# Transposes moved from TensorE to the DMA queue in a two-layer gated DeltaNet and GLA trunk

**Trace summary.** One profiled execution on the slowest core, in us unless ns is written; L12 is line 12 of the kernel. 1 busy time (PEld: TensorE's weight loads), 2 busy tenths in 40 slices (PEclk: granted clock), 3 DMA queues, 4 the chain that ended last, 5 costly groups with the idle time before them and its releaser, 6 DMA issues.

```text
span 1230.2 us, 50392 instructions; the slowest of 8 cores (1212.3 to 1230.2 us)
## 1 busy us (share of the span) xinstructions
PE 1111.0 (90%) x19824; PEld 814.6 (66%) x19824; DVE 682.2 (55%) x1546; ACT 668.0 (54%) x1909; POOL 557.7 (45%) x875
## 2 busy tenths in 40 slices
PE   3679999999999999988989999999999999999873
PEld 2567676767777776666757777677777767676441
DVE  0124555566665646655555655646666565656554
ACT  1336555556655565555545655566465655555542
POOL 9534354445544444543535544454545345444222
PEclk9789999999999999989989999999999999999886
DMA  9996011111011111167154121111111011111100
GB/s 123 153 167 89 11 45 46 39 44 46 11 46 45 45 46 40 43 79 113 45 89 95 25 67 45 45 45 45 38 35 39 19 37 37 36 37 37 37 37 35
DMA packets 38292, 66.32 MB, mean 54 GB/s; under 512 B 6800, under 2 KB 25264, under 8 KB 38064
## 3 DMA queue, kind: packets, MB, share of 16 engines
q0 software_dynamic: 27552, 27.38, 16.8%
q1 hardware_dynamic: 10512, 35.72, 8.1%
HBM read 73.69 MB, written 16.78 MB: 74 GB/s over the span
## 4 chain that ended last, share of the span: by engine, by line
PE 60%; DVE 13%; issue 11%; ACT 10%; POOL 3%; DMA 2%; DVEq 0%; ACTq 0%; POOLq 0%
PE A L518 39%; PE I L518 12%; DMA w<-w_in 2%; PE P L518 2%; DVE V L1025 2%; DVE og L1028 2%; PE RO L518 2%; ACT L866 2%; ACT og L866 1%; PE A L853 1%; ACT ET L866 1%; DVE gB L1135 1%; PE TB L812 1%; DVE S L1028 1%; PE RA L518 1%
## 5 line engine op out<-in xcount | busy, mean ns | idle before, releaser
L518 PE MATMUL A<-xT,w 128*128 128x256 bf16 (+1 forms) x2176 | 278.8, 277 | 20.6 <-DMA w<-w_in 12.2
L518 PEld LDWEIGHTS A<-xT,w 128*128 128x128 bf16 (+1 forms) x2176 | 201.0, 99 | 58.0 <-issue 29.6
L518 PE MATMUL A<-w,xT 128*128 128x512 bf16 (+1 forms) x1024 | 197.6, 331 | 5.1 <-POOL w L336 3.7
L288 POOL TENSOR_TENSOR dgw<-ident,convw 128x1024 fp32r<-128x1024 f32 x96 | 182.0, 1895 | 0.0
L518 PEld LDWEIGHTS A<-w,xT 128*128 128x128 bf16 x1024 | 80.8, 98 | 80.6 <-issue 11.3
L518 PE MATMUL A<-raw,dgw 128*128 128x256 f32 x768 | 117.4, 296 | 12.6 <-issue 7.3
L518 PE MATMUL A<-w,oT 128*128 128x512 bf16 x512 | 125.3, 389 | 3.4 <-ACT oT L866 2.4
L518 PE MATMUL I<-V 32*32 32x32 f32 (+1 forms) x7168 | 102.3, 203 | 26.0 <-DVE V L1025 14.3
L518 PEld LDWEIGHTS I<-V 32*32 32x32 f32 x7168 | 87.8, 108 | 46.8 <-issue 41.3
L518 PEld LDWEIGHTS A<-raw,dgw 128*128 128x128 f32 x768 | 100.1, 194 | 19.5 <-issue 18.0
L1028 DVE SCALAR_TENSOR_TENSOR xr<-xr,A 128x512 f32<-128x512 f32 x64 | 44.0, 688 | 110.4 <-PE A L518 110.4
(11 more groups left out here) (179 smaller groups left out, 2392.2 us busy)
## 6 DMA issues: line engine op xcount, KB each, us to landing
xr<-x SPq DMA_DIRECT2D x32, 512.0 KB, 3.8
w<-w_in POOLq DMA_DIRECT2D x14, 1024.0 KB, 24.0
xa<-x POOLq DMA_DIRECT2D x32, 256.0 KB, 4.1
x<-xr SPq DMA_DIRECT2D x16, 512.0 KB, 2.8
y<-xr SPq DMA_DIRECT2D x16, 512.0 KB, 2.6
w<-w_out POOLq DMA_DIRECT2D x4, 1024.0 KB, 39.1
lng<-ln_g SPq DMA_DIRECT2D x2, 512.0 KB, 8.6
lnb<-ln_b SPq DMA_DIRECT2D x2, 512.0 KB, 11.1
```

Source lines behind the costliest of these rows:

```text
L288: return e.tensor_tensor(out=out, in0=in0, in1=in1, op=op)
L518: return e.matmul(out, lhsT=lhsT, rhs=rhs, start=start, stop=stop)
```

**Timings so far.**

| | us |
|---|---|
| median of 3 runs (lowest to highest) | 1226.88 (1226.58 to 1227.98) |
| time of the profiled execution | 1231.72 |
| its span, slowest core | 1230.2 |
| PE busy | 1111.0 (90%) |
| DVE busy | 682.2 (55%) |
| ACT busy | 668.0 (54%) |
| POOL busy | 557.7 (45%) |
| kG of the 32 chunks written, first and last | 68.3 and 1178.2 |

**Reference program.**

```python
D_MODEL = 1024; BATCH = 8; SEQ = 2048; DEPTH = 2
...
def hybrid_layer(x, w_in, conv_w, dn_a_log, dn_dt_bias, gla_gate_w2, gla_gate_b,
                 dn_norm_g, gla_norm_g, w_out, ln_g, ln_b):
    proj = jnp.einsum("btd,de->bte", x, w_in)              # 1024 -> 3608 columns
    (dn_q, dn_k, dn_v, dn_z, dn_b, dn_a,
     g_q, g_k, g_v, g_z, g_r) = _split(proj, IN_SIZES)
    ...                                                    # conv over 4 steps, silu, l2norm of q and k
    o_dn = gated_delta_rule_chunked(q, k, v, g, beta)      # 4 heads, 128 x 128 state
    o_dn = head_rms_norm(o_dn, dn_norm_g) * jax.nn.silu(dn_z)
    ...
    o_gla = gla_chunked(gq, gk, gv, log_f)                 # 4 heads, 64 x 128 state
    o_gla = head_rms_norm(o_gla, gla_norm_g) * jax.nn.silu(g_z)
    o = jnp.concatenate([o_dn, o_gla], axis=-1)
    y = jnp.einsum("bte,ed->btd", o, w_out)
    return layer_norm(DEEPNORM_ALPHA * x + y, ln_g, ln_b)

def reference(x, ...):
    h = x
    for l in range(DEPTH):
        h = hybrid_layer(h, ...)
    return h
```

**Change tried.** The x tiles from the fifth chunk on, and all k, v, kh and og tiles, are transposed by DMA on the SP queue (26 DMAs of 128 x 128 bf16 a step), straight into SBUF. The output projection runs one step later and stands where Z and ZG stood; these two stand where it was. The norm weights, until now applied as oT was evacuated, are multiplied into the rows of w_out by VectorE once a layer. The bank TB becomes a third bank A. The host lays each slab out so that every partition reads one row of 16 KB, and w8 and w2 likewise.

```diff
     out = 2 <= it <= NU + 1
...
     use("PJ1", a1)
-    use("Z", a2)
+    use("OP0", out)
     use("CV0", a1)
     use("PJ2", a1)
     use("CV1", a1)
-    use("ZG", a2)
+    use("OP1", out)
     use("PJ3", a1)
     use("CV2", a1 and even)
-    use("OP0", out)
+    use("Z", a2)
     use("CV3", a1 and even)
-    use("OP1", out)
+    use("ZG", a2)
     use("GR", a1 and even)
-    use("XT", it <= NU - 5)
+    use("XT", it < 0)
...
-        A = [ps("A0"), ps("A1")]
+        A = [ps("A0"), ps("A1"), ps("A2")]
...
-        TB = ps("TB")
...
+            def turn(out, in_, sem):
+                e.dma_start(out=out, in_=in_, transpose=True).then_inc(S[sem], 16)
+
+            def turn_x(x):
+
+                if x >= 6:
+                    e.wait_ge(*x_turned(x - 2))
+                    e.wait_ge(*a_filled("ZG", x - 6))
+                e.wait_ge(S["xa_in%d" % (x % 4)], 16 * (x // 4 + 1))
+                for kc in range(KC):
+                    turn(xT[:, (x // 2) % 3, kc, chunk_sl(x)], xa[:, x % 4, kc * 128:(kc + 1) * 128], "xT_in%d" % (x % 2))
+
+            def turn_k(c):
+                e.wait_ge(*a_read("CV1", 2 * (c // 2) - 2))
+                if c:
+                    e.wait_ge(S["kvp_ready"], c)
+                for h in range(4):
+                    turn(kt[:, h, :], kT[:, (c // 2) % 2, h, chunk_sl(c)], "kt_in")
+
+            def turn_v(c):
+                e.wait_ge(*a_read("CV1", 2 * (c // 2) - 1))
+                for h in range(4):
+                    turn(vt[:, h, :], vT[:, (c // 2) % 2, h, chunk_sl(c)], "vt_in")
+
+            def turn_kh(c):
+                e.wait_ge(*a_read("PJ3", 2 * (c // 2) - 1))
+                if c:
+                    e.wait_ge(S["kv_filled"], ktok_count(c) - 1)
+                for pr in range(2):
+                    turn(ktok[:, pr * 128:(pr + 1) * 128], kh[:, (c // 2) % 2, pr, chunk_sl(c)], "ktok_in")
+
+            def turn_o(c):
+                e.wait_ge(S["ogD_ready"], c + 1)
+                e.wait_ge(S["ogG_ready"], c + 1)
+                if c:
+                    e.wait_ge(*a_filled("OP1", c + 1))
+                for h in range(8):
+                    turn(oT[:, h, :], og[:, h, :], "oT_in")
...
+            for it in range(-1, LAST + 1):
+                n, r, q = it, it - 1, it - 2
+                if it + 5 < NU:
+                    turn_x(it + 5)
+                if n + 1 < NU:
+                    turn_k(n + 1)
+                if 0 <= r + 1 < NU and (r + 1) % NCH < NCH - 1:
+                    turn_kh(r + 1)
+                if n + 1 < NU:
+                    turn_v(n + 1)
+                if 0 <= r < NU:
+                    turn_o(r)
+                if 0 <= q < NU:
...
+                    e.wait_ge(S["ln_done"], q + 1)
+                    e.dma_start(out=dst[c * 128:(c + 1) * 128, :], in_=xr[:, q % 2, :]).then_inc(S["stored%d" % (q % 2)], 16)
...
             def load_w(l, s):
...
+                e.dma_start(out=w_slab(l, s), in_=w_d[l, s]).then_inc(w_in[(NSLAB * l + s) % NSLOT], 16)
...
+            def out_proj(it, half):
+                q = it - 2
+                l = layer(q)
+                name = "OP%d" % half
+                bank = a_bank(name, it)
+                e.wait_ge(S["oT_in"], 16 * 8 * (q + 1))
+                e.wait_ge(S["wo_ready"], 2 * l + half + 1)
+                a_free(name, it)
...
+            def scale_wo(l):
...
+                    for g in range(2):
+                        ws = w_slab(l, WO0_ + half)[:, 4 * g:4 * g + 4, :]
+                        ins = e.tensor_scalar(out=ws, in0=ws, scalar1=gain[:, g, l:l + 1], scalar2=None, op0=ALU.mult)
+                    ins.then_inc(S["wo_ready"], 1)
...
+        "w_slabs": f(np.stack(slabs, axis=1)),
+        "w8_t": f(w8.transpose(1, 0, 2, 3)),
```

More of the change, by code:

```diff
@@ L53, in a_order @@
     a2 = 0 <= it < NU
-    out = 1 <= it <= NU
+    out = 2 <= it <= NU + 1
     names = []
@@ L95, in build @@
     x_d = din("x", [T, D])
-    w_in_d = din("w_in", [DEPTH, D, D_IN])
+    w_d = din("w_slabs", [DEPTH, NSLAB, 128, KC, 512])
+    w8_d = din("w8_t", [128, DEPTH, KC, 24])
     conv_d = din("conv_wt", [128, DEPTH, 12, 4])
@@ L143, in build @@
         Ms = LL[0:64]
-        TT = sb("TT", [128, 2, 4, 128], BF16)
+        TT = sb("TT", [128, 4, 128], BF16)
         kG = sb("kG", [128, 4, 128], BF16)
         kdec = sb("kdec", [128, 2, 4, 128], BF16)
-        vp = sb("vp", [128, 2, 4, 128], BF16)
+        vp = sb("vp", [128, 4, 128], BF16)
         attn = sb("attn", [128, 2, 4, 128], BF16)
-        wT = sb("wT", [128, 2, 4, 128], BF16)
+        wT = sb("wT", [128, 4, 128], BF16)
         zb = sb("zb", [128, 4, 128], BF16)
@@ L158, in build @@
         ktok = sb("ktok", [128, 256], BF16)
+        kt = sb("kt", [128, 4, 128], BF16)
+        vt = sb("vt", [128, 4, 128], BF16)
         R32 = sb("R32", [128, 2, 128])
@@ L231, in a_bank, with x_turned, ktok_count @@
         def a_bank(name, it):
-            return A[A_USE[name, it] % 2]
+            return A[A_USE[name, it] % 3]
         def a_filled(name, it):
             k = A_USE[name, it]
-            return S["a%d_filled" % (k % 2)], k // 2 + 1
+            return S["a%d_filled" % (k % 3)], k // 3 + 1
         def a_read(name, it):
             k = A_USE[name, it]
-            return S["a%d_read" % (k % 2)], k // 2 + 1
+            return S["a%d_read" % (k % 3)], k // 3 + 1
         def a_sem(name, it, what):
-            return S["a%d_%s" % (A_USE[name, it] % 2, what)]
+            return S["a%d_%s" % (A_USE[name, it] % 3, what)]
+        def x_turned(x):
+            if x < 4:
+                return a_read("XT", x - 4)
+            return S["xT_in%d" % (x % 2)], 16 * KC * ((x - 4) // 2 + 1)
+        def ktok_count(r):
+            return r - r // NCH + 1
         def w_slab(l, s):
@@ L261, in sp_prog @@
             e.wait_ge(*w_loaded(0, GQK_))
-            for n in range(NU + 2):
-                if n < NU:
+            def turn(out, in_, sem):
[7 more added lines that the diff above has]
+                    turn(xT[:, (x // 2) % 3, kc, chunk_sl(x)], xa[:, x % 4, kc * 128:(kc + 1) * 128], "xT_in%d" % (x % 2))
@@ new lines, in turn_o, with load_ln @@
+            def turn_o(c):
[5 more added lines that the diff above has]
+                    turn(oT[:, h, :], og[:, h, :], "oT_in")
+            def load_ln(l):
+                if l:
+                    e.wait_ge(S["ln_done"], NCH * l)
+                e.dma_start(out=lng[:], in_=lng_d[l].partition_broadcast(128)).then_inc(S["ln_in"], 16)
+                e.dma_start(out=lnb[:], in_=lnb_d[l].partition_broadcast(128)).then_inc(S["ln_in"], 16)
@@ new lines, in sp_prog @@
+            for it in range(-1, LAST + 1):
[11 more added lines that the diff above has]
+                if 0 <= q < NU:
+                    dst = x1_d if layer(q) == 0 else y_d
+                    c = q % NCH
+                    e.wait_ge(S["ln_done"], q + 1)
+                    e.dma_start(out=dst[c * 128:(c + 1) * 128, :], in_=xr[:, q % 2, :]).then_inc(S["stored%d" % (q % 2)], 16)
+                if 0 <= n < NU:
+                    src = x_d if layer(n) == 0 else x1_d
@@ L270, in sp_prog @@
                     e.dma_start(out=xr[:, n % 2, :], in_=src[c * 128:(c + 1) * 128, :]).then_inc(S["xr_in%d" % (n % 2)], 16)
[L271 to L282, removed]
+                for l in layers:
+                    if it == (NCH * l + 1 if l else 0):
+                        load_ln(l)
             e.wait_ge(S["stored0"], 16 * (NU // 2))
@@ L296, in load_x @@
                 if n >= 4:
[L297 removed]
+                    e.wait_ge(*(a_filled("XT", n - 8) if n < 8 else x_turned(n - 4)))
                 if layer(n):
@@ L344, in pool_prog @@
             load_x(3)
[L345 to L349, removed]
+            e.dma_start(out=w8[:], in_=w8_d).then_inc(S["w8_in"], 16)
+            e.dma_start(out=w2[:], in_=w2_d).then_inc(S["w2_in"], 16)
             load_w(0, GQK_)
@@ L418, in pool_prog @@
                     scaled_params()
+                if it == 16:
+                    e.wait_ge(*a_filled("Z", 15))
+                    load_w(1, WO0_)
+                    e.wait_ge(*a_filled("ZG", 15))
+                    load_w(1, WO1_)
                 if it == -3:
@@ L500, in pool_prog @@
                     e.tensor_copy(out=elast[:, b % 3], in_=src).then_inc(S["elast_ready"], 1)
+                if 0 <= it - 2 < NU:
+                    e.wait_ge(S["mv_ready"], it - 1)
+                    e.tensor_scalar(out=ve, in0=mv[:, 1:2], scalar1=EPS, scalar2=None, op0=ALU.add).then_inc(S["ve_ready"], 1)
+                    e.wait_ge(S["ve_ready"], it - 1)
+                    tt(rstd, ve, mhalf[:, 0:1], ALU.pow).then_inc(S["rstd_ready"], 1)
                 if 0 <= it + 2 < NU:
@@ L522, in a_free @@
                 k = A_USE[name, it]
-                if k >= 2:
-                    e.wait_ge(S["a%d_read" % (k % 2)], k // 2)
+                if k >= 3:
+                    e.wait_ge(S["a%d_read" % (k % 3)], k // 3)
```

(152 more changed lines are left out.)

60 lines of the change are left out of this document (14 added, 46 removed).

**Forecast.** The prediction took TensorE to set the pace in the steady stretch and loading to bound the start: 1227 - 72 (transposes) - 15 (start) + 10 (end) + 10 (inverse waits) = 1160 us, range 1105 to 1290.

**Effect.** The edit cost 13.5% of the run time.

The changed kernel takes 1392.88 us (1391.09 to 1403.12) against 1227.98 us: ratio 1.1349, interval 1.1325 to 1.1373. It is 165 us slower. The ratio leaves out runs in which the cores of one die ran slower at a lower clock, such as the one of 1403.12 us.

The account below looks back on a forecast made before the run.

Parts of the forecast that it names:

- that the SP queue keeps up: Condition for all the gain: 26 transposes in a step of about 34 us leave the SP queue 1.3 us for each, in order.
- The strongest way to a slower kernel: Each transpose holds the SP queue 1.5 us: a step of 39 us, not 35.8, kernel about 1330 us; slower given 0.28.
- The 72 us of TensorE: Transposes of og, k, v, kh and 28 of 32 x chunks leave TensorE; 72 us, to come off the time almost whole.
- The waits of the triangular inverse: Waits of the triangular inverse that the transposes used to cover; 10 us added to the time.
- The start: Early stretch bound by loading; longer slab rows should bring the slabs sooner, 15 us less, estimated from TensorE's idle time.
- The end: Last output projection waits for eight transposes and their landing; some 10 us added.

**Why the prediction was wrong.**

The prediction was 1160 us, 1105 to 1290, from 72 us of transposes taken off a TensorE that was busy 96% of the steady stretch. The measured time is 1393 us.

**The step that failed: that the SP queue keeps up.** The prediction said that all its gain held only if a transpose cost the SP queue, which issues its DMAs one after another, less than 1.3 us (26 in a step of 34 us), and took that for the likely case without a row for it. The median issue of a 128 x 128 transpose is 1.23 us in the trace, but some take 2.5 us, and the 26 of a steady step take 36.2 us, 1.39 us each; 2.4 us of standing until a store lands come on top, so the queue needs about 40 us where TensorE had needed 35.8 us a step. That is the main cause: a step went from 35.80 to 39.58 us, which over 31 steps is 117 of the 159 us between the two profiled executions. With the 16 transposes of x and og replaced by two plain copies of the same bytes the kernel fell from 1393 to 1271 us, 122 us of the 165; with four useless transposes more a step it rose to 1524 us; with one load moved so that the queue did not stand behind a store it fell to 1341 us. The DMA engines were busy 24% of the steady stretch with the transposes and with the copies alike, so it was not the bytes. The strongest way to a slower kernel, as the prediction put it (1.5 us each, a step of 39 us, 1330 us), had the right mechanism and almost the right step, 39.6 us; it was given too small a chance, and its 1330 us lay outside the prediction's own range.

The Trainium skill, "VectorE: DVE Perf Modes", The three transpose paths, gives 1309 ns for a 128 x 128 bf16 transpose by DMA. Read as the time that one transpose holds its queue, the trace agrees within 6% with its median of 1233 ns. The prediction quoted this figure, saw that 26 of them come to 34 us, close to a full step, and set it aside. The Trainium skill, "Advanced Engine Details and Errata", X-Bar Transpose (TRN2), says that transpose DMAs are as fast as regular ones. Here one plain copy of 256 KB held the queue for 0.5 to 0.6 us and the eight transposes of it for about 11 us. The measurement decides.

**The 72 us of TensorE were mis-sized.** They were added up from groups whose times overlap: all matmul groups of the kernel before sum to 1396.9 us, while TensorE was busy 1111.0. With the plain copies for x and og, which leave TensorE exactly the changed kernel's work, it is busy 1062.4 us, so 48.6 us came off, not 72. In the changed kernel itself it fell by 18 us only: while TensorE waited for oT, the turned og (64.0 us from 652 to 1150 us), its granted clock fell from 1.00 to 0.93 of full in that stretch, some of it thus at the lower level of 1.2 GHz, and a matmul of the output projection took 461 ns, not 389.

**The waits of the triangular inverse were short too.** They were put at 10 us. From 652 to 1150 us TensorE waited 8.8 us for steps of the inverse (tiles V, BO and TT) in the kernel before. In the same stretch it waits 35.6 us (V, U and LL) with the plain copies for x and og, and 23.2 us when in addition k's and v's products come from PSUM. Even by the latter that is about 1 us a step more, some 30 us in all, an estimate from these waits and the steps of 35.80 and 34.82 us.

**A second new wait lay under the first.** The prediction counted only what left ScalarE and TensorE. The transposed k and v now come from SBUF and not from PSUM, the memory that TensorE writes, and VectorE's three products of them with the decay factors stand while GpSimd works: with the plain copies for x and og they took 1.36, 0.76 and 1.48 us, not 0.68 each, and a step 36.2 us. With the same products fed from PSUM besides, a step took 34.8 us and the kernel 38 us less. The changed kernel's products are as slow (1.23, 0.76 and 1.37 us), but its chain is the queue's; what they cost there was not tried.

**The start went the other way.** Longer slab rows were to give 15 us. Loading went at 163 to 171 GB/s from 20 to 60 us, against 138 and 174 before, so there was little to gain. The new k and v transposes of the first step stand in the queue while the slabs load: 18.2 and 18.6 us for four each, where 5 to 6 us is usual, and the first kG (VectorE's product of the first chunk's k) comes 26.5 us later. With two slabs loaded later it came 13.1 us sooner; what makes the other half was not separated.

**The end** was forecast at 10 us more and is 15.7 us more, from the last kG on; with plain copies for x and og it is 3 us.

**What to carry to other kernels.**

Moving work off the busiest engine pays only as far as the engine or queue that takes it has room: multiply the count per step by the time that one instruction holds that queue, in order, with every wait that stands in the same queue, before counting the gain. A budget that comes out at about the step is a forecast of a new bottleneck, not of a tie, and a load that waits for a store just issued belongs behind independent work. When operands move from PSUM to SBUF, look at what GpSimd does at the same time as the instructions that read them.

**What the runs showed of the hardware.**

In a steady step a plain DMA held the SP queue for 0.49 and 0.63 us at 256 KB, and for no longer at 512 KB (0.33 and 0.52 us); a DMA transpose of 32 KB held it for 1.09 us at least and 1.23 us in the median, with the DMA engines three quarters idle. At the start, while slabs loaded and the DMA engines were full, the first eight transposes still held it for 1.40 us each (11.23 us), the next eight for some 4.6 us each (18.18 and 18.56 us for four); why only the later ones, no run shows.

VectorE and GpSimd hold each other up when both work on SBUF alone. VectorE (kG, kdec and vp are its products of k and v with the decay factors) and then GpSimd (dgw are diagonal matrices that it makes of the convolution weights) in the timeline of the changed kernel:

```profile
689.73 0.86 DVE L1047 TENSOR_TENSOR kG<-kt,E 128x512 bf16<-128x512 bf16 x1
690.52 0.68 DVE L1047 TENSOR_TENSOR kdec<-kt,E 128x512 bf16<-128x512 bf16 x1
691.12 2.38 DVE L1047 TENSOR_TENSOR vp<-vt,E 128x512 bf16<-128x512 bf16 x1
```

```profile
688.15 1.89 POOL L351 TENSOR_TENSOR dgw<-ident,convw 128x1024 fp32r<-128x1024 f32 x1
690.00 0.65 POOL L444 CAST raw<-zero 128x6 fp32r<-128x6 f32 x1
690.61 2.35 POOL L351 TENSOR_TENSOR dgw<-ident,convw 128x1024 fp32r<-128x1024 f32 x1
692.90 0.65 POOL L464 CAST halo<-raw 128x6 fp32r<-128x6 f32 x1
```

vp starts at 691.12, while GpSimd's second dgw runs to 692.96, and ends 0.5 us after it: 2.38 us, not 0.68. The hold goes both ways: GpSimd's tiny casts, 0.19 us alone, take 0.65 us beside kG and vp. With the products fed from PSUM they run beside the same GpSimd work and neither is held:

```profile
695.84 0.68 DVE L1049 SCALAR_TENSOR_TENSOR vp<-I,E 128x512 bf16<-128x512 f32 x1
...
695.21 1.90 POOL L350 TENSOR_TENSOR dgw<-ident,convw 128x1024 fp32r<-128x1024 f32 x1
```

The Trainium skill, "SBUF — State Buffer", SBUF: two separate sides, describes an exclusive lock on a port pair that the two engines share, held for a whole instruction, also when VectorE has two SBUF inputs. The trace agrees: 2.38 us with both inputs in SBUF, 0.68 us with one in PSUM.
